# Half-shifted 128-bin convolutions, accumulators that begin with h, and 4 MB expert loads in a turned loop, on one core

## The chip, the cores and the metric

The kernel runs on one core of a Trainium2 chip; nothing else runs on the chip. The metric is device time in microseconds (us) of one execution, as the median over runs. Everything is float32 or made of exact bfloat16 or fp32r parts of it. The expert weights alone are 32 x 12 MB = 384 MB (402.65e6 bytes), all of which are read once.

## What is computed

One encoder layer over 256 tokens of width 1024: a normalised projection, a Hyena mixer (two gated long convolutions over the tokens) beside attention, then a mixture of 32 experts of which each token takes four. Cut to what this change touches:

```python
kern = jnp.concatenate([fwd, jnp.zeros((1, HYENA_ORDER, HYENA_WIDTH), f32), bwd[1:][::-1]], axis=0)
return kern / jnp.sum(jnp.abs(kern), axis=0, keepdims=True)      # (2L, order, width), L = 256
...
K = jnp.fft.rfft(kern, axis=0)
y = v.astype(jnp.float32)
for o, gate in enumerate((x1, x2)):
    Y = jnp.fft.rfft(y, n=2 * L, axis=1)
    conv = jnp.fft.irfft(Y * K[None, :, o, :], n=2 * L, axis=1)[:, :L]
    y = gate.astype(jnp.float32) * (conv + y * hyena_d[o].astype(jnp.float32))
...
m = sigmoid(gate_hyena) * (A @ w_hyena_up) + sigmoid(gate_attn) * (B @ w_attn_up)
h = x + m @ w_out
...
for each expert e:                                     # w1[e]: 1024 x 2048, w2[e]: 1024 x 1024
    hb = clamped_swiglu(xb @ w1[e] + b1[e])
    y[e] = hb @ w2[e] + b2[e]
out = h + sum over the chosen experts of gate * y[e]
```

## The kernel before

Five engines run side by side and hand over by semaphores, each in the order in which its code is written; SP (SyncE) issues nearly all loads.

**Front, up to about 258 us.** The projection `u @ w_in` is worked off in units of 1 MB. A unit is loaded by SP, rounded to fp32r by ACT (`round_unit`, L1086), its rest is taken by DVE (`rest_of_unit`, L432), and PE multiplies three split products (L629 to L631). Groups of these products, the transforms and the attention stand in one written order, `GROUPS`; group number n uses PSUM bank n % 8 (`BANK`), so PE can begin a group only when the bank's group before it has been copied out ("drained"). The names in this order that matter here: `nrm0`, `nrm1` (sums of the filters' absolute values), `kf..` (filter spectra), `z4` to `z11` (Hyena projections, called x10 to x21 where they are units), `fa..` and `fb..` (forward transforms of the two convolutions), `ia..` and `ib..` (the inverse ones), `pt..`, `pv..` (attention's probabilities turned and multiplied with v), `ga0` (first gate projection behind them), `gh..` (the gate projections of unit 11 and after, ahead of `fb`).

A convolution is a discrete transform of 511 points as matmuls with a table `basis` of cosines (r = 0) and sines (r = 1) over 256 bins, in two halves k of 128 bins, each contracted over 256 tokens in two halves t: 8 matmuls of 128x512 forward, 8 back. The filter spectra are made so too (L707). Before them, POOL makes sums and differences of the filter's two sides (L1758, L1760), ACT the absolute values, DVE adds them (`habs`, L1383 to L1385), and PE sums them over the partitions with a matrix of ones, which puts the norm on each of 128 rows (L700). DVE's `take_spectrum` then takes the reciprocal of that (L1434), scales each spectrum by it and by the bin's weight (L1440) and adds the skip weight `hyena_d` to the cosine half (L1444). `filter_product` (L1467 to L1475) multiplies spectra with 12 operations of 128x512.

**Expert loop, from 260 us.** An expert's weights are 12 chunks of 1 MB, 8 of w1 and 4 of w2. They go through a ring of 16 slots; SP fills the ring ahead (`first(...)`), and then waits, load by load, for the product that frees the slots it overwrites (`wait_used`: `chunk_used`, or `hidden_full` and `y_full` for an expert's last chunk of w1 and w2). w1 is loaded as four pairs of chunks (2 MB, two rows of w1 = 16 KB in a row per partition), w2 as four single chunks (1 MB, two rows of w2 = 8 KB). Eight turns of four experts each run in a hardware loop of `TURNS`: `hidden` (L932 the bias, L943 64 matmul records over 8 chunks), turned gates or a gather of a later expert's tokens (L911), `turn_hidden` (L953), `second` (L974), and after each second expert `combine` (L996), which adds two experts' results into the four PSUM banks `acc`. These banks are zeroed by matmuls of bf16 zeros (`zlhs`, L886) ahead of the loop. PE makes the first tokens' gather (`gather_first`, L921), the list of experts with over 64 tokens (`lp`, `ls`), and then enters the loop. Behind it DVE adds h (`xh`) to the four banks (L1718) and SP stores.

## Time and profile before

| | |
|---|---|
| median of 3 runs | 1186.68 us (1186.63 to 1187.86) |
| the profiled execution | 1190.74 us |
| its span (first to last instruction) | 1188.9 us |
| busy share of PE, DVE, ACT, POOL | 90%, 30%, 16%, 3% |
| moved by DMA in all | 436.21 MB, mean 367 GB/s |
| mean granted clock of TensorE | 0.987 of full speed |

Times of the trace are those of the profiled execution, counted from the start of its span; what lies outside the span is 1190.74 - 1188.9 = 1.84 us. A busy share is an average over stretches that have different limits: the front, in which engines hand work to each other, and the loop, in which PE and the DMA queue both seem full. An issue of a load by SP ("SPq") takes no time of the DMA engines; its data follow in the queue behind those of earlier loads.

### The profile page before, as it was taken

How to read it: one execution, taken by the hardware profiler on the slowest of the kernel's cores; microseconds unless marked ns; L12 is line 12 of the kernel's file. 1: busy time of each engine (PE TensorE's matmuls, PEld its weight loads, DVE VectorE, ACT ScalarE, POOL GpSimd, SP SyncE). 2: the span in 40 equal slices, each digit the busy share in tenths (PEclk: the TensorE clock that was granted, in tenths of full speed). 3: DMA queues.
4: the chain of work that ended last, by engine and by line, in shares of the span. 5: the costliest groups of instructions: out<-in, count | busy, mean ns of one | idle time of the engine just before them, and what ended most of it. 6: DMA issues, size and time to landing. Idle time of an engine off the chain costs nothing.

```text
span 1188.9 us, 14576 instructions
## 1 busy us (share of the span) xinstructions
PE 1075.8 (90%) x5824; PEld 519.1 (44%) x5825; DVE 350.8 (30%) x667; ACT 188.9 (16%) x277; POOL 36.5 (3%) x32
## 2 busy tenths in 40 slices
PE   5998999989999899899899989998998898989997
PEld 5766979863333333333333333333333333333332
DVE  5897654651221221212112121212121212121212
ACT  4433533450010101000100010001000100010000
POOL 1600001030000000000000000000000000000000
PEclk9998999989999999999999999999999999999999
DMA  9432539749999999999999999999999999999995
GB/s 290 142 89 66 183 104 323 309 177 429 424 426 427 425 426 428 425 425 429 424 426 428 425 424 429 425 426 428 424 426 428 424 426 428 424 426 428 424 426 207
DMA packets 63171, 436.21 MB, mean 367 GB/s; under 512 B 6928, under 2 KB 25449, under 8 KB 30313
## 3 DMA queue, kind: packets, MB, share of 16 engines
q1 hardware_dynamic: 62200, 433.70, 88.9%
q10 hardware_dynamic: 946, 2.17, 0.6%
q8 instruction: 17, 0.28, 0.1%
q14 instruction: 8, 0.07, 0.0%
HBM read 434.21 MB, written 1.05 MB: 366 GB/s over the span
## 4 chain that ended last, share of the span: by engine, by line
PE 65%; DMA 20%; DVE 8%; ACT 3%; issue 2%; DVEq 0%; SPq 0%; ACTq 0%
PE ps L943 27%; DMA ring<-in_expert_w 20%; PE ps L974 15%; PE ps L996 3%; PE ps L911 3%; ACT shared L1255 3%; PE ps L629 2%; PE ps L630 2%; PE ps L631 2%; PE ps L953 2%; DVE slot_parts L432 1%; PE ps L932 1%; DVE shared L1644 1%; DMA ring<-in_w_in 1%; PE ps L827 1%
## 5 line engine op out<-in xcount | busy, mean ns | idle before, releaser
L943 PE MATMUL ps<-ring,shared 128*64 128x512 f32 x2048 | 449.6, 593 | 17.6 <-DMA ring<-in_expert_w 17.6
L943 PEld LDWEIGHTS ps<-ring,shared 128*64 128x64 f32 x2048 | 146.3, 137 | 302.6 <-issue 258.8
L974 PE MATMUL ps<-ring,shared 128*64 128x512 f32 x1024 | 231.7, 606 | 11.5 <-ACT shared L1255 11.5
L1644 DVE TENSOR_SCALAR shared<-ps 128x512 f32<-128x512 f32 x32 | 22.1, 692 | 421.1 <-PE ps L943 421.1
L1265 ACT ACTIVATE shared<-shared 128x512 f32<-128x512 f32 x32 | 20.2, 632 | 751.6 <-DVE shared L1644 751.6
L974 PEld LDWEIGHTS ps<-ring,shared 128*64 128x64 f32 x1024 | 72.3, 139 | 152.1 <-issue 136.9
L1657 DVE COPY shared<-ps 64x512 f32<-64x512 f32 x32 | 21.8, 683 | 319.3 <-PE ps L974 319.3
L996 PE MATMUL ps<-shared 128*128 128x512 f32 x128 | 59.2, 605 | 12.5 <-DVE shared L1658 12.5
L629 PE MATMUL ps<-u_parts,slot_parts 128*128 128x256 f32 x224 | 66.4, 296 | 2.6 <-DVE slot_parts L432 1.1
L432 DVE TENSOR_TENSOR slot_parts<-ring,slot_parts 128x2048 fp32r<-128x2048 f32 x24 | 56.0, 2331 | 40.2 <-ACT slot_parts L1086 40.2
L630 PE MATMUL ps<-slot_parts 128*128 128x256 f32 x224 | 65.3, 292 | 0.0
L631 PE MATMUL ps<-u_parts,slot_parts 128*128 128x256 f32 x224 | 65.2, 291 | 0.0
L911 PE MATMUL ps<-sel,shared 128*128 128x128 bf16 x768 | 48.5, 219 | 16.2 <-ACT shared L1255 16.2
L1255 ACT COPY shared<-ps 128x512 f32<-128x512 f32 x82 | 47.9, 584 | 87.1 <-PE ps L953 33.5
L911 PEld LDWEIGHTS ps<-sel,shared 128*128 128x128 bf16 x768 | 43.0, 98 | 32.4 <-ACT shared L1255 19.4
L1086 ACT CAST slot_parts<-ring 128x2048 fp32r<-128x2048 f32 x24 | 45.7, 1904 | 48.3 <-PE ps L631 24.3
L953 PE MATMUL ps<-tab,shared 128*128 128x128 f32 x128 | 23.8, 308 | 28.5 <-ACT shared L1255 16.2
L629 PEld LDWEIGHTS ps<-u_parts,slot_parts 128*128 128x128 f32 x224 | 44.9, 201 | 4.3 <-issue 1.8
L630 PEld LDWEIGHTS ps<-slot_parts 128*128 128x128 f32 x224 | 45.0, 201 | 0.3 <-issue 0.2
L631 PEld LDWEIGHTS ps<-u_parts,slot_parts 128*128 128x128 f32 x224 | 44.9, 201 | 0.0
L996 PEld LDWEIGHTS ps<-shared 128*128 128x128 f32 x128 | 23.0, 189 | 49.0 <-issue 29.5
L953 PEld LDWEIGHTS ps<-tab,shared 128*128 128x128 f32 x128 | 17.7, 207 | 34.5 <-ACT shared L1255 34.5
(244 smaller groups left out, 807.7 us busy)
## 6 DMA issues: line engine op xcount, KB each, us to landing
ring<-in_expert_w SPq DMA_DIRECT2D x128, 2048.0 KB, 28.4
ring<-in_expert_w SPq DMA_DIRECT2D x128, 1024.0 KB, 31.3
ring<-in_w_in SPq DMA_DIRECT2D x17, 1024.0 KB, 5.8
ring<-in_w_out SPq DMA_DIRECT2D x4, 1024.0 KB, 8.7
ring<-in_w_hyena_up SPq DMA_DIRECT2D x2, 1024.0 KB, 8.1
ring<-in_w_attn_up SPq DMA_DIRECT2D x4, 512.0 KB, 13.2
xh<-in_x SPq DMA_DIRECT2D x2, 512.0 KB, 3.7
out<-xh SPq DMA_DIRECT2D x4, 256.0 KB, 2.7
```

Of the source, the lines that this page charges most:

```text
L432: eng.tensor_tensor(rest, unit_raw(n), rounded.bitcast(F32), ALU.subtract).then_inc(unit_lo[n % 2], 1)
L629: pe.matmul(out_, wlo[:, k, :], uhi[:, k, :], start=(k == 0), stop=False)
L630: pe.matmul(out_, whi[:, k, :], ulo[:, k, :], start=False, stop=False)
L631: mm = pe.matmul(out_, whi[:, k, :], uhi[:, k, :], start=False, stop=(k == KD - 1))
L911: mm = pe.matmul(bank[:, k * P:(k + 1) * P], parts[:, a, t, first_col:first_col + 2 * P - 1:2], sel[:, t, :], start=(t == 0 and a == 0), s ...
L943: mm = pe.matmul(hid[h * 64:(h + 1) * 64, b, :], cols[:, k, :], w[:, c * 512:(c + 1) * 512], start=False, stop=(k == 7), skip_group_check= ...
L953: mm = pe.transpose(tbk[:, i * P:(i + 1) * P], hact[:, i // 2, (i % 2)::2], ident)
L974: mm = pe.matmul(ybk[h * 64:(h + 1) * 64, :], lhs, w[:, kk, wd * 512:(wd + 1) * 512], start=False, stop=(f == 7), skip_group_check=True)
L996: pe.matmul(acc[t][w], gT[:, 2 * w + t, :], yab[:, w, :], start=False, stop=False, skip_group_check=True).then_inc(comb if t and w else ad ...
L1086: act.copy(unit_parts(n)[0], unit_raw(n)).then_inc(unit_hi, 1)
L1255: act.copy(dst, ps[:, bank, :]).then_inc(t_free, 1)
L1644: v.tensor_scalar(glu, hid[:, :, 0::2], LIMIT, None, ALU.min).then_inc(glu_ready, 1)
```

## The change

Two parts.

**Convolutions.** The length is made 512 with a half-shifted frequency (odd multiples of pi/512), so that 128 bins for even and odd tokens (f = 0, 1) suffice: even and odd tokens are transformed apart over the same 128 bins, and their sum and difference are the spectrum at a bin and at its mirror. PE needs 4 matmuls where it needed 8. The sum and the difference of the filter's sides come out of the filter matmuls directly, as POOL adds the weights beforehand (`wsum`); the sides' absolute sum is a maximum of absolute sum and difference. The norm is computed as one row (`nrm0`, `nrm1` with one output row), copied to SBUF by ACT (`nrow`), turned into a column by eight small matmuls (`cn`), and its reciprocal is multiplied into the short convolution's taps; the skip weight times the norm is added to the filter's first tap (`tap0_ready`) before the transform. New waits: PE's `cn` for `nrow_ready`, and `kf000` for `tap0_ready`.

```diff
-            pe.wait_ge(habs_ready, 1)
-            pe.wait_ge(pm_ready, 8)
+            pe.wait_ge(habs_ready, 2)
+            for o in range(2):
+                bk = begin(f"nrm{o}")
+                for f in range(2):
+                    mm = pe.matmul(bk[0:1, :], ones[:, 0:1], habs[:, f, o, :], start=(f == 0), stop=(f == 1))
+                end(mm, f"nrm{o}")
...
             def filter_spectrum(o):
-                end(pe.matmul(begin(f"nrm{o}"), ones, habs[:, o, :], start=True, stop=True), f"nrm{o}")
-                for k in range(2):
+                for f in (1, 0):
                     for r in range(2):
-                        g = f"kf{o}{r}{k}"
+                        g = f"kf{o}{r}{f}"
                         bk = begin(g)
-                        for t in range(2):
-                            src = fsum[:, t, o, :] if r == 0 else hk[:, t, o, 1, :]
-                            mm = pe.matmul(bk, basis[r][t][:, k * P:(k + 1) * P], src, start=(t == 0), stop=(t == 1))
-                        end(mm, g)
-
+                        if r == 0 and f == 0:
+                            pe.wait_ge(tap0_ready, 1)
+                        end(pe.matmul(bk, forward_of[r][f], hk[:, f, o, r, :], start=True, stop=True), g)
+
+            pe.wait_ge(nrow_ready, 1)
+            bk = begin("cn")
+            for j in range(8):
+                mm = pe.matmul(bk[:, j:j + 1], nrow[:, j * P:(j + 1) * P], ones[0:1, 0:1], start=True, stop=True)
+            end(mm, "cn")
...
             def forward(prefix, y):
 
-                for k in range(2):
+                for f in (1, 0):
                     for r in range(2):
-                        g = f"{prefix}{r}{k}"
-                        bk = begin(g)
-                        for t in range(2):
-                            mm = pe.matmul(bk, basis[r][t][:, k * P:(k + 1) * P], y[:, t, :], start=(t == 0), stop=(t == 1))
-                        end(mm, g)
+                        g = f"{prefix}{r}{f}"
+                        end(pe.matmul(begin(g), forward_of[r][f], y[:, f, :], start=True, stop=True), g)
...
-            for t in range(2):
-                bk = begin(f"ia{t}")
-                for n, (r, k) in enumerate([(r, k) for k in range(2) for r in range(2)]):
-                    mm = pe.matmul(bk, basis[r][k][:, t * P:(t + 1) * P], spec[:, r, k, :], start=(n == 0), stop=(n == 3))
-                end(mm, f"ia{t}")
+            for f in range(2):
+                bk = begin(f"ia{f}")
+                for r in range(2):
+                    mm = pe.matmul(bk, inverse_of[r][f], spec[:, r, f, :], start=(r == 0), stop=(r == 1))
+                end(mm, f"ia{f}")
```

VectorE's and ScalarE's part of it:

```diff
+            for o in range(2):
+                wait_filled(act, f"nrm{o}")
+            for o in range(2):
+                drains(act.copy(nrow[:, o * HW:(o + 1) * HW], ps[0:1, BANK[f"nrm{o}"], :]), f"nrm{o}")
+            for o in range(2):
+                wait_drained(act, f"nrm{o}")
+            act.copy(mark[:, 7:8], mark[:, 5:6]).then_inc(nrow_ready, 1)
...
+            def take_odd_part(prefix, count):
+
+                wait_filled(act, f"{prefix}10")
+                for r in range(2):
+                    g = f"{prefix}{r}1"
+                    act.copy(vodd[:, r, :], ps[:, BANK[g], :]).then_inc(drained[BANK[g]], 1)
+
...
+            for n, f in enumerate((1, 0)):
+                v.wait_ge(abs_ready, n + 1)
+                v.tensor_tensor(habs[:, f], absf[:, f, :, 0, :], absf[:, f, :, 1, :], ALU.max).then_inc(habs_ready, 1)
...
+            v.wait_ge(nrow_ready, 1)
+            link(v.tensor_tensor(drow, drow, nrow.rearrange("p (o n) -> p o n", o=2), ALU.mult))
+            v.tensor_tensor(hk[0:1, 0, :, 0, :], hk[0:1, 0, :, 0, :], drow, ALU.add).then_inc(tap0_ready, 1)
+            wait_filled(v, "cn")
+            drains(v.reciprocal(rn[:], ps[:, BANK["cn"], 0:8]), "cn")
+            wait_drained(v, "cn")
...
+                    g = f"kf{o}{r}0"
+                    wait_filled(v, g)
+                    wait_drained(v, f"kf{o}{r}1")
+                    v.tensor_tensor(kf[:, o, r, 0, :], ps[:, BANK[g], :], kodd[:, r, :], ALU.add)
+                    drains(v.tensor_tensor(kf[:, o, r, 1, :], ps[:, BANK[g], :], kodd[:, r, :], ALU.subtract), g)
...
+                for r in range(2):
+                    g = f"{prefix}{r}0"
+                    wait_filled(v, g)
+                    wait_drained(v, f"{prefix}{r}1")
+                    v.tensor_tensor(vboth[:, r, 0, :], ps[:, BANK[g], :], vodd[:, r, :], ALU.add).then_inc(both_ready, 1)
+                    drains(v.tensor_tensor(vboth[:, r, 1, :], ps[:, BANK[g], :], vodd[:, r, :], ALU.subtract), g)
+                v.wait_ge(both_ready, 2 * o + 2)
+                for r in range(2):
+                    wait_drained(v, f"{prefix}{r}0")
+                kr_, ks = kf[:, o, 0], kf[:, o, 1]
+                v.tensor_tensor(prod[:, 0], vboth[:, 0], kr_, ALU.mult)
+                link(v.tensor_tensor(prod[:, 1], vboth[:, 1], ks, ALU.mult))
+                link(v.tensor_tensor(realpart, prod[:, 0], prod[:, 1], ALU.subtract))
+                v.tensor_tensor(prod[:, 0], vboth[:, 0], ks, ALU.mult)
+                link(v.tensor_tensor(prod[:, 1], vboth[:, 1], kr_, ALU.mult))
+                v.tensor_tensor(spec[:, 0, 0, :], realpart[:, 0, :], realpart[:, 1, :], ALU.add).then_inc(spec_ready, 1)
+                v.tensor_tensor(spec[:, 0, 1, :], realpart[:, 0, :], realpart[:, 1, :], ALU.subtract).then_inc(spec_ready, 1)
+                link(v.tensor_tensor(prod[:, 0], prod[:, 0], prod[:, 1], ALU.add))
+                v.tensor_tensor(spec[:, 1, 0, :], prod[:, 0, 0, :], prod[:, 0, 1, :], ALU.add).then_inc(spec_ready, 1)
+                v.tensor_tensor(spec[:, 1, 1, :], prod[:, 0, 0, :], prod[:, 0, 1, :], ALU.subtract).then_inc(spec_ready, 1)
```

**Loop.** The four `acc` banks begin with h itself (`start_from_h`, fp32 matmuls of the identity with `xh`); w1 is loaded in pieces of 4 MB (four rows, 32 KB per partition) and w2 in two of 2 MB (16 KB), but the first w1 of expert 0 in two halves, and the last expert's w1 as 4, 2, 1 and 1 MB and its w2 in four single chunks. The loop is turned: expert 0's `hidden` lies ahead of it and each body finishes expert j and begins j + 1; the last turn is written out, the overflow list is made in the middle of expert 0's products, and the last expert's activation, combine and output copies are split in halves.

```diff
+
+            row, k = part // W1_ROWS * W1_ROWS * P, part % W1_ROWS
+            src = expert_w1[0, e, row:row + W1_ROWS * P, :].rearrange("(p k) n -> p k n", k=W1_ROWS)[:, k:k + count, :]
+            eng.dma_start(ring[:, slot * SLOT:(slot + count) * SLOT].rearrange("p (k n) -> p k n", k=count), src).then_inc(done, 16)
...
+            for k in (0, 2):
+                sp.wait_ge(chunk_used, k + 2)
+                load_w1(sp, 1, 4 + k, 2, k, loads_of(NSLOT)[0])
             with sp.Fori(0, TURNS - 1) as it:
...
-                    wait_used(it * GROUP + last // CHUNKS, it * (GROUP * 10) + 10 * (last // CHUNKS), last % CHUNKS)
+                    used = n - NSLOT + PIECES[n % CHUNKS] - 1
+                    wait_used(it * GROUP + used // CHUNKS, it * (GROUP * 10) + 10 * (used // CHUNKS), used % CHUNKS)
...
+            for k in (4, 6, 7, 8, 9, 10, 11):
+                n = NCH - CHUNKS + k
+                e, part = divmod(n - NSLOT + (k == 4), CHUNKS)
+                wait_used(e, 10 * e, part)
+                if k < 8:
+                    load_w1(sp, NE - 1, k, 2 if k == 4 else 1, n % NSLOT, tail_ld[k])
+                else:
+                    src = expert_w2[0, NE - 1, 2 * P * (k - 8):2 * P * (k - 7), :].rearrange("(p k) n -> p k n", k=2)
+                    sp.dma_start(ringw(n % NSLOT, 0, SLOT).rearrange("p (k n) -> p k n", k=2), src).then_inc(tail_ld[k], 16)
...
+            def start_from_h(t, w):
+
+                return pe.matmul(acc[t][w], ident, xh[:, t, w * 512:(w + 1) * 512], start=True, stop=False, skip_group_check=True)
...
+            start_from_h(0, 0)
+            start_from_h(0, 1)
+            start_from_h(1, 0)
...
+
+            wait_drained(pe, "lg")
             pe.wait_ge(hn_ready, 4)
             pe.wait_ge(sel_ready, 1)
             gather_first(0)
-
-            pe.wait_ge(over_ready, 1)
-            bk = begin("lp")
-            end(pe.matmul(bk[0:96, 0:1], tri16[0:96, 0:96], over[0:96, :], start=True, stop=True), "lp")
             wait_drained(pe, "rk")
             gather_first(1, ybk)
...
+            def wait_first_chunk(k):
+
+                if k in (0, 2):
+                    pe.wait_ge(first_ld[k // 2], 16)
+                elif k == 4:
+                    pe.wait_ge(t_free, 3)
+                    pe.wait_ge(loads_of(4)[0], 16)
+
+            products_of_hidden(0, wait_first_chunk, 2, xg[:, 0, :, 0:SLOTS], after={1: overflow_places, 3: overflow_lists})
+            start_from_h(1, 1).then_inc(comb, 1)
             pe.wait_ge(pad_rows, 2)
...
+            for j in range(GROUP - 1):
+                finish_expert(TURNS - 1, j)
+                hidden_of_next(TURNS - 1, j, j == 2)
+            pe.wait_ge(y_used, NE)
+            combine_one(0, False)
+            turn_half(0)
+            second(1, 1, CHUNKS * 3, None, NE, 10 * TURNS + 1, True)
+            pe.wait_ge(y_used, NE + 1)
+            pe.wait_ge(y_other, 1)
+            combine_one(1, True)
...
+                v.wait_ge(added, n_over * 3 + (3 * (NE // 2 - 1) + 2 * t + 1))
+                v.tensor_copy(xh[:, t, 0:512], ps[:, 2 * t, :]).then_inc(out_dve, 1)
```

How the order of the instructions moves. TensorE at the filter spectra of the first filter, before; the names in brackets are the semaphores that it waits for, `ps` is PSUM, `dft` the table:

```order
L700 MATMUL ps<-shared,tab 128x512 [waits in_dft,filter_sums_ready,bank_drained0,habs_ready,in_tab]
L707 MATMUL ps<-shared,dft 128x512 [waits bank_drained1]
L707 MATMUL ps<-shared,dft 128x512
L707 MATMUL ps<-ring,dft 128x512 [waits bank_drained2]
L707 MATMUL ps<-ring,dft 128x512
L707 MATMUL ps<-shared,dft 128x512 [waits bank_drained3]
L707 MATMUL ps<-shared,dft 128x512
L707 MATMUL ps<-ring,dft 128x512 [waits bank_drained4]
L707 MATMUL ps<-ring,dft 128x512
L629 MATMUL ps<-u_parts,slot_parts 128x256 [waits bank_drained5,unit_rest1]
```

After:

```order
L730 MATMUL ps<-shared,tab 1x512 [waits bank_drained2,habs_ready,in_tab]
L730 MATMUL ps<-shared,tab 1x512
L730 MATMUL ps<-shared,tab 1x512 [waits bank_drained3]
L730 MATMUL ps<-shared,tab 1x512
L746 MATMUL ps<-tab,ring 128x1 [waits bank_drained4,norm_row_ready,in_dft]
L746 MATMUL ps<-tab,ring 128x1 x7
L741 MATMUL ps<-ring,dft 128x512 [waits bank_drained5]
L741 MATMUL ps<-ring,dft 128x512 [waits bank_drained6]
L741 MATMUL ps<-ring,dft 128x512 [waits filter_tap_ready,bank_drained7]
L741 MATMUL ps<-ring,dft 128x512 [waits bank_drained0]
L658 MATMUL ps<-u_parts,slot_parts 128x256 [waits bank_drained1,unit_rest1]
```

Eight matmuls of the transform are four now; ahead of them stand the norms of both filters, with one output row, and the eight small `cn` matmuls (L746). PE waited once for other engines here and then ran through; now it waits at three places, for `habs_ready`, `norm_row_ready` and `filter_tap_ready`. The next projection (`L629` before, `L658` after) stands behind all of them.

VectorE at the product of the second convolution and the attention result behind it, before. This is the second half of bins; six rows of the same lines stand ahead of it for the first half:

```order
L1467 TENSOR_TENSOR shared<-ps,shared 128x512 [waits bank_filled5,spec_ready]
L1469 TENSOR_TENSOR shared<-ps,shared 128x512
L1471 TENSOR_TENSOR shared<-ps,shared 128x512 [waits bank_filled6]
L1472 TENSOR_TENSOR shared<-ps,shared 128x512 [waits dve_step]
L1473 TENSOR_TENSOR ring<-shared 128x512
L1475 TENSOR_TENSOR ring<-shared 128x512 [waits bank_drained6]
L1514 TENSOR_TENSOR mixer_rests<-ps,slot_parts 128x256 [waits attention_out_rounded,b1_parts_placed,spec_ready]
```

After, from the last of the four sums and differences on (L1662, L1663; `ring` holds the odd part that ACT copied):

```order
L1663 TENSOR_TENSOR shared<-ps,ring 128x512
L1668 TENSOR_TENSOR shared<-shared 128x1024 [waits bank_drained1,bank_drained0,even_and_odd_ready]
L1669 TENSOR_TENSOR shared<-shared 128x1024
L1670 TENSOR_TENSOR ring<-shared 128x1024 [waits dve_step]
L1671 TENSOR_TENSOR shared<-shared 128x1024 [waits dve_step]
L1672 TENSOR_TENSOR shared<-shared 128x1024
L1673 TENSOR_TENSOR ring<-ring 128x512 [waits dve_step]
L1674 TENSOR_TENSOR ring<-ring 128x512
L1675 TENSOR_TENSOR shared<-shared 128x1024
L1676 TENSOR_TENSOR ring<-shared 128x512 [waits dve_step]
L1677 TENSOR_TENSOR ring<-shared 128x512
L1714 TENSOR_TENSOR mixer_rests<-ps,slot_parts 128x256 [waits attention_out_rounded,b1_parts_placed]
```

The attention result's rest (L1514 before, L1714 after), which gives `pv0`'s bank back to PE for `ga0` (eight groups later in `GROUPS`, before and after), stays behind the whole product. Behind the four sums stand ten operations, six of them 1024 wide.

SyncE's loads in the loop, before; the first row is the end of an expert's turn:

```order
L557 ISA [waits y_full]
L557 DMA ring<-in_expert_w 128x4096
L484 REGISTER_ALU
L557 ISA [waits chunk_used]
L557 DMA ring<-in_expert_w 128x4096
L484 REGISTER_ALU
L557 ISA [waits chunk_used]
L557 DMA ring<-in_expert_w 128x4096
```

After, from the loads ahead of the loop:

```order
L578 ISA [waits chunk_used]
L578 DMA ring<-in_expert_w 128x4096
L578 ISA [waits hidden_full]
L578 DMA ring<-in_expert_w 128x4096
L578 ISA [waits y_full]
L578 DMA ring<-in_expert_w 128x8192
L503 REGISTER_ALU
L578 ISA [waits chunk_used]
L578 DMA ring<-in_expert_w 128x8192
L503 REGISTER_ALU
L578 ISA [waits chunk_used]
L578 DMA ring<-in_expert_w 128x4096
```

A piece of 4 MB (128x8192) waits for `y_full`, that is for the last product of an expert, or for the last of the four chunks that it overwrites.

## Rows read from the trace of the kernel before

**Rows 1.** The page, section 2: moved in each of 40 slices.
```profile
GB/s 290 142 89 66 183 104 323 309 177 429 424 426 427 425 426 428 425 425 429 424 426 428 425 424 429 425 426 428 424 426 428 424 426 428 424 426 428 424 426 207
```
**Rows 2.** Windows: us from the start, busy us per engine, PEclk, DMA share, GB/s.
```profile
267.00:1171.00 904.00, 820.08 (x4270) 312.56 (x4266) 166.81 (x376) 74.22 (x118) 0.00 (x0) 0.99 1.01 426
671.00:688.00 17.00, 16.27 (x78) 5.37 (x78) 1.63 (x3) 0.41 (x1) 0.00 (x0) 1.00 1.01 430
661.00:669.00 8.00, 7.84 (x31) 2.86 (x28) 2.67 (x4) 0.63 (x1) 0.00 (x0) 1.00 1.02 426
749.50:757.50 8.00, 6.46 (x50) 3.15 (x46) 2.67 (x4) 1.22 (x2) 0.00 (x0) 1.00 1.01 420
80.00:100.00 20.00, 14.73 (x52) 7.32 (x50) 19.51 (x29) 3.87 (x7) 0.00 (x0) 0.99 0.06 20
247.00:258.00 11.00, 8.08 (x43) 6.80 (x44) 4.66 (x27) 6.59 (x9) 0.00 (x0) 0.57 0.76 306
```
**Rows 3.** The page, section 6: kind of load, KB each, median us to landing.
```profile
ring<-in_expert_w SPq DMA_DIRECT2D x128, 2048.0 KB, 28.4
```
**Rows 4.** The chain that ended last: start, us, what; starts of turns.
```profile
260.12 13.75 PE ps L943 x64
...
372.42 13.76 PE ps L943 x64
...
831.52 13.76 PE ps L943 x64
...
949.58 13.76 PE ps L943 x64
```
**Rows 5.** The timeline of the loop's entry: start, us, engine, line, operation.
```profile
248.20 1.49 PE L886 MATMUL ps<-b1p,zlhs 128*128 128x512 bf16 x3 [0.22 <-issue]
...
252.76 3.76 PE L921 MATMUL ps<-shared 128*128 128x128 f32 x16 [1.19 <-DVE shared L1662]
...
256.39 2.20 PE L921 MATMUL ps<-shared 128*128 128x128 f32 x16
...
259.03 1.22 DVE L416 TENSOR_TENSOR shared<-shared 128x1024 f32<-128x1024 f32 x1
...
263.77 10.58 SPq L557 DMA_DIRECT2D ring<-in_expert_w  x6
```
**Rows 6.** Groups by line and form in 30 to 200.
```profile
L812 PE MATMUL ps<-dft,ring 128*128 128x256 f32 x32 | 7.1, 379 | 0.0
...
L758 PE MATMUL ps<-ring,dft 128*128 128x512 f32 x16 | 7.0, 592 | 0.0
...
L1434 DVE RECIPROCAL shared<-ps 128x512 f32<-128x512 f32 x2 | 6.7, 3352 | 0.0
...
L1440 DVE SCALAR_TENSOR_TENSOR shared<-ps,tab,shared 128x512 f32<-128x512 f32 x8 | 5.8, 749 | 0.2
...
L1467 DVE TENSOR_TENSOR shared<-ps,shared 128x512 f32<-128x512 f32 x4 | 2.8, 690 | 0.1
...
L1383 DVE TENSOR_TENSOR shared<-shared 128x1024 f32<-128x1024 f32 x1 | 2.3, 2319 | 0.0
```
**Rows 7.** The timeline around the query/key root and the rest of unit 6.
```profile
61.55 0.22 ACT L1140 ACTIVATE stat<-stat 128x20 f32<-128x20 f32 x1 [4.79 <-DVE stat L1401]
...
64.37 2.28 DVE L432 TENSOR_TENSOR slot_parts<-ring,slot_parts 128x2048 fp32r<-128x2048 f32 x1
```
**Rows 8.** The timeline around the gate projections, 133 to 170.
```profile
136.42 2.29 DVE L432 TENSOR_TENSOR slot_parts<-ring,slot_parts 128x2048 fp32r<-128x2048 f32 x1 [0.90 <-ACT slot_parts L1086]
...
163.43 0.78 DVE L1514 TENSOR_TENSOR mixer_rests<-ps,slot_parts 128x256 fp32r<-128x256 f32 x2
...
166.19 0.39 PE L629 MATMUL ps<-u_parts,slot_parts 128*128 128x256 f32 x1
```
**Rows 9.** The chain that ended last, and the timeline, at the kernel's end.
```profile
1163.45 3.65 PE ps L943 x16
...
1181.49 3.71 PE ps L996 x8
...
1185.23 0.69 DVE L1718 TENSOR_TENSOR xh<-ps,xh 128x512 f32<-128x512 f32 x1 [0.17 <-PE ps L996]
```

524 lines of the change are left out of this document (312 added, 212 removed).

## The prediction

> **What bounds the kernel now.** I read the page's sections 1 and 2 first. PE is busy 90% of the span, so a kernel bound by TensorE would be the first guess, but the GB/s line tells another story: from the tenth of 40 slices on it stands at 424 to 429 and never falls before the last [rows 1]. The windows say the same with more precision: over 904 us from 267 the DMA share is 1.01 and the queue moves 426 GB/s [rows 2]. Stretches in which only w1 moves (2 MB loads, 16 KB in a row per partition) show 430; the four in which only w2 moves (1 MB, 8 KB in a row) show 420 to 426, of which the lowest and the highest stand there. A load takes 28.4 us from issue to landing [rows 3], six times its own 4.9 us at that rate: it queues behind others. Last the chain: one turn of four experts takes 112.3 us at first (260.12 to 372.42), when the ring is ahead, and 118.06 later (831.52 to 949.58) [rows 4], when PE has caught up with the loads: 48 MB (50.3e6 bytes) at 426 are 118.1. So from the first load behind the 16 that are preloaded to the last landing the kernel is 368 MB (385.9e6 bytes) / 426 = 906 us of DMA. The rest is the part before that load (263.77 [rows 5]) and the tail behind the last one. An edit counts only if it moves one of these three.
>
> **The changes up to the first gather: about -6.**
> Filters and first convolution. VectorE loses three sums of some 2.2 us (the first stands in [rows 6]) for two 1024-wide maxima at the 1.22 of the row of L416 [rows 5]: -4.3. Per filter it loses a reciprocal (3.35), four operations of 0.75 and two more of 0.75, 7.85, and gets four of 0.69 instead: twice -5.1. New are two one-partition operations 1024 wide and two tiny ones, +2.9. The product (L1467 to L1475) has 12 x 0.69 = 8.3, of which successive ones overlap by a little (7.6), and gets 8 of 0.6 and 6 of about 1.17: 11.9, +4.3 each time. PE loses half of its transform matmuls. An fp32 matmul leaves two records of together 0.88 (L758: 16 records in 7.0); 16 records go for the two filters and 8 for fa, -7.0 and -3.5, against two row matmuls and two norm sums more, each of 512 columns, +3.7. But the spectra wait for two new things: the norm row, which ScalarE copies behind the query/key root, and the first filter tap, behind a rest_of_unit on VectorE. I put these stalls at 1.7 and 3.9 (that root ran at 61.55 and this rest to 66.65 [rows 7]; one-partition copies, two operations of 1.2 and the matmuls ahead of them make the rest); behind them on PE stands the projection x10, so PE waits in full. PE's work: -7.0 - 3.5 + 3.7 = -6.8; + 5.6 = -1.2; and of the 5.3 that PE idled in 80 to 100 [rows 2], where it waited for VectorE ahead of the first product, I let 4.2 go. At the end of x21: -5.4. These 4.2 hang on VectorE having less to do to the end of that product: -4.3 - 10.2 + 2.9 + 4.3 = -7.3.
> First inverse (ia). Its 16 matmuls take 7.0 and become 8: -3.5. The softmax chain of VectorE and ScalarE moves with x21 alone, though, and the rest of unit 11, which ends at 138.7 (136.42 + 2.29 [rows 8]) 1.4 before its projection begins, is then late by some 2.1: -6.5 at the end of the projections.
> Second convolution. fb saves 3.5 on PE, but PE then comes to ga0 (166.19 [rows 8]) and there it must have pv0's bank back, which L1514 drains, which VectorE does only after the product; that is now 4.3 longer and starts with copies of ScalarE. From the end of the projections I count 16.9 to ga0, where it was 14.9: +2.0. PE stands idle where the saving was. Second inverse (ib): 32 matmuls in 7.1 [rows 6], half the columns: -3.4, of which I give 2 back, as behind such an idle stretch the granted clock fell: 0.57 over 247 to 258 [rows 2]. Together -6; bounds -12 (no stall shows) and 0 (all double).
>
> **Entry of the loop: +3.9.** Three zeroing matmuls (1.49 [rows 5]) become three fp32 matmuls with h. The trace has the same kind in L996, four matmuls in 8 records and 3.71 [rows 9], so 0.93 each at full clock and 1.85 at half: three take 2.8 or 5.5. The mean granted clock here is 0.57 [rows 2]; as such matmuls keep PE busier I take 4.9, and the rank sums behind them, which began at 251.2, start 1.9 late. Back come the overflow lists and b1's products, which lie between the second gather's end (258.59) and the first expert at 260.12 and leave a copy of 0.6 there, -1.0, and a gather at full clock (2.20 against 3.76), -1.4: -0.5, bounds -2.5 and +2.
> Then the loads. The first released slots are taken as before, about 3.5 behind the first product. Until the end of expert 0 four loads of 2 MB can be issued, at 3.5, 7, 10.4 and 13.9; at 4.9 each they last to 25.0. The next is w1 of expert 2 in one piece of 4 MB, whose fourth slot comes free with expert 0's last product, at 27.7. Before, the pair needed only w2's first two chunks. With 1.8 from issue to data the queue is empty for some 4.4: one hole that nothing gives back, as all behind it is DMA. At expert 1 I count 3.3 us of margin, later more. +4.4; bounds 0 and 9.
>
> **Rate of the queue: -10.** Loads now have 32 KB (w1) and 16 KB (w2) in a row per partition. Take a fixed cost per row: 16 KB at 430 and 8 KB at 423 (between the two rows of w2) give 1/430 - 1/423 = -3.85e-5, hence 433.6 for 32 KB and 430 for 16 KB. 255.9e6 bytes of w1 and 130.0e6 of w2 took 595.0 + 307.4 (902 of the 906) and take 590.1 + 302.4: -9.9. Bounds: 0 (the rate is the queue's) and -15 (w1 gains twice what the fixed cost says). The Trainium skill (DMA: Bandwidth & Descriptors, Specifications) gives a fabric ceiling of 435 GB/s; that would allow at most 906 - 887 = 19 us here, an estimate from that page alone.
>
> **Tail: -1.2.** The last w1 pair lands at 1163.45, the span ends at 1188.9: 25.4 [rows 9]. Now w1's last chunk comes alone, but PE still has the 4 MB piece's products to do, so chunk 7 is done 4.0 behind its landing; the first combine (3.7) then lies under the split activation, turn and second product take 7.6, copies, one combine and the store 9: 24.3. The added instructions of the copies are off the path.
>
> PE's turn of 112.3 loses two waits for a combine, and stays below the new 50.3e6/432 = 116.5: the loop stays with the queue.
>
> Sum: -6.0 - 0.5 + 4.4 - 9.9 - 1.2 = -13.2. The profiled execution had 1190.74 (span 1188.9), 4.06 above the median; 1190.74 - 13.2 - 4.06 = **1173.5**.
>
> **The rivals.**
> *The rate stays.* 426 is the queue's rate whatever the row: for it speaks that w1 and w2 differ by 0 to 2%, scarcely more than the windows of w2 among themselves. Then 1183.4; if rows are cut at 16 KB so that only w2 gains (5.0), 1178.4. The Trainium skill (HBM Reference, Specifications (TRN2)) says that a core that streams alone gets about 425 GB/s, bounded by its 16 engines; by that rule the time is that 1183.
> *The stalls of the front don't show.* The tap and norm waits and the one for L1514 lie beside projections: front -12, entry -1.5: -20.2, 1166.5. For it: VectorE has 11.6 us less to do before the first product. Against: both waits have x10 queued behind.
> *Slower: longer rows slow the queue.* Partitions then read at a pitch of 32 KB instead of 16. The other terms give 3.3, so it decides below 906 us x 426 / 909.5 = 424.5 GB/s, and the kernel is slower by over 0.2% below 423.3. At w2's lowest 420 for all: 919.1, +12.9, 1196.3. Against: in this trace the longer row is the faster. [...]
> *The queue empties again.* If the 4 MB piece also comes late for experts 1 to 3, up to three more holes of 4.4: 1186.7, no change. Against: my margin of 3.3.
>
> **How the numbers follow.** Forecast 0.55, rate stays or is cut 0.17, stalls don't show 0.15, slower queue 0.09, more holes 0.04. The likeliest case gives 1173.5. The range, 1160 to 1185, leaves out the slow queue, most of the holes and the far ends. A change of 0.2% (2.4 us) is what can be told from none. Faster: 0.55 + 0.15 + 0.13 of the 0.17; same: 0.04 + 0.03 + 0.01; slower: 0.09.
>
> **What would show it.** In the changed trace: PE's last transform of x21's time near 109; idle PE of about 4 us before ga0; the first hidden product near 253.6; one stretch with no GB/s about 279 to 283, and none after it; windows of w1 alone at 433 and of w2 alone at 430; the end 24 us behind the landing of w1's last chunk. I am wrong if the w1 windows stand at 430 or below, if holes return with every expert, or if turns of the late loop don't fall from 118 to about 116.5.

## The result and the profile after

| | before | after |
|---|---|---|
| median (lowest to highest), executions | 1186.84 us (1185.40 to 1189.80), 20 | 1180.04 us (1177.46 to 1188.07), 20 |
| ratio, 95% interval | | 0.9948 [0.9936, 0.9959] |
| the profiled execution | 1190.74 | 1178.06 |
| its span | 1188.9 | 1176.2 |

The change makes the kernel faster by 6.2 us by the ratio (4.9 to 7.6 by its interval; the medians differ by 6.8) where 13.2 were forecast; 1180.0 lies inside the range of 1160 to 1185, and far from its centre of 1173.5. Two things have to be seen before the parts are compared.

**The two profiled executions are not two typical ones.** Between them the time differs by 12.7, almost the forecast. But the profile of before, at 1190.74, is slower than any of the twenty executions in the table, and that of after is one of its fastest. A second profiled execution of the kernel before, unchanged, took 1186.26 with a span of 1184.4 (it was expected to end its router at 243 to 245, and did at 243.3); below, "before, again" is this one, and the differences are taken against it.

**The executions of after fall into two groups.** Fifteen of the twenty took 1177.5 to 1181.3, with a mean granted clock of 0.983 to 0.990, and five 1186.2 to 1188.1, at 0.980 or 0.981, with nothing in between. Before has one spread. The upper group is as slow as before; the first experiments say what it is.

The loop after, first in the page (section 2, moved in each of 40 slices):

```profile
GB/s 279 110 120 73 178 215 223 307 227 369 431 437 430 429 429 428 429 437 431 430 429 429 428 435 433 431 429 429 428 430 436 431 430 429 429 428 436 432 419 235
```

then in windows from its first product to 300 and behind it, and two windows inside the first of them (us, PE, PEld, DVE, ACT, POOL busy, PEclk, DMA share, GB/s):

```profile
254.12:300.00 45.88, 42.44 (x235) 16.72 (x234) 11.74 (x27) 7.81 (x11) 4.27 (x2) 1.00 0.83 343
300.00:1150.00 850.00, 773.52 (x3992) 297.72 (x3994) 155.44 (x351) 68.31 (x108) 0.00 (x0) 0.99 1.00 430
278.00:280.00 2.00, 2.00 (x12) 0.74 (x10) 0.00 (x0) 0.00 (x0) 0.00 (x0) 1.00 0.47 188
280.00:282.00 2.00, 2.00 (x14) 0.81 (x12) 0.27 (x1) 0.00 (x0) 0.00 (x0) 1.00 0.00 0
```

and the same two stretches of before, again:

```profile
256.04:300.00 43.96, 39.99 (x225) 16.42 (x222) 14.43 (x28) 6.87 (x9) 4.26 (x2) 1.00 0.90 374
300.00:1150.00 850.00, 771.41 (x3984) 293.01 (x3986) 156.32 (x356) 69.26 (x109) 0.00 (x0) 1.00 1.01 426
```

The 426 of [rows 2] is 430 now. In the first 46 us the queue moves less than before: at 278 it runs dry, and at 280 to 282 nothing moves at all. A queue that ran at its later rate from the first product on would have needed 45.88 x 343/430 = 36.6 us for what it moved, so it is 9.3 behind; before it is 43.96 x (1 - 374/426) = 5.4 behind. The hole costs 3.9 us.

The end of the chain of after (start, us, what), which answers to [rows 4]:

```profile
839.87 3.63 PE ps L1065 x8
...
956.73 3.63 PE ps L1065 x8
...
1094.81 28.37 DMA ring<-in_expert_w
1123.22 7.09 PE ps L988 x32
...
1157.79 1.92 PE ps L1073 x8
...
1169.13 2.00 PE ps L1073 x7
```

A late turn takes 116.86 where it took 118.06. The last wait for data ends at 1123.2; from there PE works off two experts without one. The last `hidden` is a single run of 64 records, 13.73 long (before it was cut by a wait for the last pair), and the combines at the end are 1.9 and 2.0 where 3.71 stood.

The front of after (PE from the timeline, and one row of VectorE; L746 is `cn`, L741 the filter spectra, L793 is `ia`'s transform, L768 `fb`, L848 `ib`, L910 the router, L926 `start_from_h`, L974 the first gather, L988 the first hidden product):

```profile
62.25 1.91 PE L746 MATMUL ps<-tab,ring 1*128 1x1 f32 x16 [1.52 <-issue]
...
68.78 1.96 PE L741 MATMUL ps<-ring,dft 128*128 128x512 f32 x4 [1.03 <-DVE ring L1625]
...
105.57 3.59 PE L793 MATMUL ps<-ring,dft 128*128 128x512 f32 x8
...
142.39 3.59 PE L768 MATMUL ps<-ring,dft 128*128 128x512 f32 x8
...
159.14 1.41 DVE L1714 TENSOR_TENSOR mixer_rests<-ps,slot_parts 128x256 fp32r<-128x256 f32 x4
...
159.70 0.55 PE L658 MATMUL ps<-u_parts,slot_parts 128*128 128x256 f32 x1 [5.43 <-DVE mixer_rests L1714]
...
184.35 1.84 PE L848 MATMUL ps<-dft,ring 128*128 128x128 f32 x15
...
237.73 2.09 PE L910 MATMUL ps<-dft,shared 128*128 128x32 f32 x10
239.63 5.47 PE L926 MATMUL ps<-xh,tab 128*128 128x512 f32 x6
...
246.49 7.71 PE L974 MATMUL ps<-shared 128*128 128x128 f32 x32 [0.64 <-DVE shared L1868]
254.12 2.37 PE L988 MATMUL ps<-ring,shared 128*64 128x512 f32 x10
```

and of before, again (L1760 is GpSimd's difference of the filter's sides, L700 the norm, and L758, L732, L812, L873, L921 and L943 stand in the same places as above):

```profile
53.62 3.19 POOL L1760 TENSOR_TENSOR ring<-ring 128x512 f32<-128x512 f32 x1
...
57.03 2.04 PE L700 MATMUL ps<-shared,tab 128*128 128x512 f32 x2 [4.13 <-issue]
...
110.61 1.88 PE L758 MATMUL ps<-ring,dft 128*128 128x512 f32 x4
...
147.41 7.03 PE L732 MATMUL ps<-ring,dft 128*128 128x512 f32 x16
...
185.41 1.89 PE L812 MATMUL ps<-dft,ring 128*128 128x256 f32 x8
...
241.29 2.02 PE L873 MATMUL ps<-dft,shared 128*128 128x32 f32 x16
...
248.04 3.75 PE L921 MATMUL ps<-shared 128*128 128x128 f32 x16 [1.19 <-DVE shared L1662]
...
251.66 3.04 PE L921 MATMUL ps<-shared 128*128 128x128 f32 x16
...
256.04 8.35 PE L943 MATMUL ps<-ring,shared 128*64 128x512 f32 x38
```

Where the time went, stage by stage, from these starts (the first hidden product is expert 0's first product, L943 and L988):

| stage | before, again | after | difference | forecast |
|---|---|---|---|---|
| to the first inverse (`ia`) | 110.61 | 105.57 | -5.0 | -5.4 |
| from there to `fb` | 36.80 | 36.82 | 0.0 | -1.1 |
| from `fb` to `ib` | 38.00 | 41.96 | +4.0 | +2.0 |
| from `ib` to the router's end | 57.90 | 55.47 | -2.4 | -1.4 |
| to the first hidden product | 12.73 | 14.30 | +1.6 | -0.5 |
| to the end of the span | 928.4 | 922.1 | -6.3 | -6.7 |
| sum | 1184.4 | 1176.2 | -8.2 | -13.1 |

The loop gave what was forecast, to 0.4 us. The front with the entry gave 1.9 of 6.5 in this execution, one of the quick ones of after (2.0 below its median; before, again was 0.6 below its own, hence 8.2 - 2.0 + 0.6 = 6.8). In a quarter of the executions it gave less than nothing.

### The profile page after: what moved, and what is told of

Read it like the earlier page. It is cut to its first block, busy times and chain, and to the rows that moved or that the text cites. A ratio compares the mean times of both kernels' runs of the same rounds, so it can differ in the third digit from the quotient of the medians.

```text
span 1176.2 us, 13972 instructions
## 1 busy us (share of the span) xinstructions
PE 1064.3 (90%) x5773; PEld 514.8 (44%) x5773; DVE 344.3 (29%) x667; ACT 196.3 (17%) x295; POOL 28.4 (2%) x26
## 4 chain that ended last, share of the span: by engine, by line
PE 57%; DMA 30%; DVE 7%; ACT 3%; issue 1%; SPq 0%; DVEq 0%; ACTq 0%
DMA ring<-in_expert_w 30%; PE ps L988 24%; PE ps L1043 12%; PE ps L1065 5%; ACT shared L1423 2%; PE ps L658 1%; PE ps L660 1%; PE ps L659 1%; PE ps L964 1%; PE ps L1009 1%; DVE slot_parts L451 1%; DMA ring<-in_w_in 1%; PE ps L935 1%; PE ps L864 1%; PE ps L974 1%
## 5 line engine op out<-in xcount | busy, mean ns | idle before, releaser
L988 PE MATMUL ps<-ring,shared 128*64 128x512 f32 x2048 | 452.7, 597 | 30.8 <-DMA ring<-in_expert_w 30.5
L988 PEld LDWEIGHTS ps<-ring,shared 128*64 128x64 f32 x2048 | 148.1, 138 | 315.7 <-issue 263.9
L658 PE MATMUL ps<-u_parts,slot_parts 128*128 128x256 f32 x224 | 65.7, 294 | 9.5 <-DVE mixer_rests L1714 5.4
L1065 PE MATMUL ps<-shared 128*128 128x512 f32 x120 | 55.5, 605 | 0.0
L964 PE MATMUL ps<-sel,shared 128*128 128x128 bf16 x720 | 45.9, 220 | 10.3 <-ACT shared L1423 10.3
L964 PEld LDWEIGHTS ps<-sel,shared 128*128 128x128 bf16 x720 | 41.2, 114 | 25.4 <-issue 13.1
L658 PEld LDWEIGHTS ps<-u_parts,slot_parts 128*128 128x128 f32 x224 | 44.5, 199 | 11.6 <-issue 6.8
```

The costliest lines, as they stand in the source:

```text
L658: pe.matmul(out_, wlo[:, k, :], uhi[:, k, :], start=(k == 0), stop=False)
L964: mm = pe.matmul(bank[:, k * P:(k + 1) * P], parts[:, a, t, first_col:first_col + W1_ROWS * (P - 1) + 1:W1_ROWS], sel[:, t, :], start=(t = ...
L988: mm = pe.matmul(hid[h * 64:(h + 1) * 64, b, :], cols[:, k, :], w[:, c * 512:(c + 1) * 512], start=False, stop=(k == 7), skip_group_check= ...
L1065: pe.matmul(acc[t][w], gT[:, 2 * w + t, :], yab[:, w, :], start=False, stop=False, skip_group_check=True).then_inc(comb if t and w else ad ...
```

## The experiments

| | what | median (range), executions | ratio, 95% | in an upper group |
|---|---|---|---|---|
| after | | 1180.04 (1177.46 to 1188.07), 20 | 0.9948 [0.9936, 0.9959] | 5 |
| conv_only | convolutions alone | 1192.35 (1182.52 to 1194.77), 12 | 1.0016 [0.9994, 1.0038] | 7 |
| loop_only | loop alone | 1180.31 (1179.88 to 1182.07), 5 | 0.9944 [0.9931, 0.9957] | 0 |
| short_rows | after, rows of 16 and 8 KB | 1192.13 (1184.56 to 1196.09), 12 | 1.0021 [0.9999, 1.0042] | 7 |
| no_hole | after, one piece in halves | 1185.16 (1177.21 to 1187.34), 12 | 0.9966 [0.9949, 0.9984] | 8 |
| before_again | before, unchanged | 1186.26, 1 | | |
| pool_pieces | after, GpSimd's sums in 8 | 1188.57 (1176.75 to 1191.25), 12 | 1.0001 [0.9983, 1.0020] | 10 |
| filler | after, two matmuls more | 1179.98 (1178.42 to 1182.41), 6 | 0.9931 [0.9917, 0.9946] | 0 |
| straight | after, gather reads a straight row | 1176.13 (1175.22 to 1183.30), 5 | 0.9898 [0.9883, 0.9913] | 1 |
| before_idle | before, five more sines (2.2) ahead of the second | 1191.35 (1187.55 to 1195.31), 11 | 1.0029 [1.0016, 1.0043] | about 5 |
| conv_filler | conv_only and filler | 1184.99 (1183.78 to 1187.13), 10 | 0.9980 [0.9971, 0.9989] | 0 |
| loop_straight | loop_only, no_hole, straight | 1175.57 (1174.64 to 1177.16), 4 | 0.9902 [0.9887, 0.9916] | 0 |
| best | after, filler, straight, no_hole | 1175.31 (1173.47 to 1176.49), 4 | 0.9892 [0.9878, 0.9906] | 0 |

Each ratio is against executions of before on the same chip, whose medians were 1186.8 to 1187.4. Where a version has two groups, its median says mostly how many executions fell into the upper one, so the groups are compared: the middle (the median within a group) of after's fifteen lower executions is 1179.29, that of its upper five 1187.17.

### The two halves: conv_only and loop_only

`conv_only` is before with the transforms, spectra and products of after, and before's loads, zeroed accumulators and loop. `loop_only` is the reverse; its core:

```diff
-            for k in range(2):
-                start_zeroing(0, k)
+            start_from_h(0, 0)
+            start_from_h(0, 1)
...
+    W1_ROWS, W2_ROWS = 4, 4
```

> The kernel before with the convolution half of the change alone (loop, loads and accumulators as before). The profile of the changed kernel reaches the end of the router 8.2 us earlier than before (239.8 against 248.0). Theory A, that the front's gain goes through to the end since the queue only starts earlier: about -8 us against before, ratio 0.993. Rival B, that part of it is lost at the loop's entry: -4 to -5. The prediction on record had -6 for it.

> The kernel before with the loop half alone: h in the accumulators, turned loop, 4 MB and 2 MB loads, small ends. Terms read from the changed kernel's profile: entry +2.3, hole in the queue +4, tail -1.6. Theory A, that longer rows give the queue only about 3 us between medians: +1 to +3 against before. Rival B, that they give the 9 to 10 of the prediction: -4 to -5.

Both expectations missed. `conv_only` has neither its -8 nor its -4 to -5, and `loop_only` gained 6.7 by the ratio where at most 5 was expected. The whole gain is the loop's: 0.9944 alone, 0.9948 with the convolutions. `conv_only` gains nothing: five executions at 1182.5 to 1185.9 and seven at 1191.7 to 1194.8. Lower group against lower group, the convolutions are worth 1.9 without the loop half (1185.54, before 1187.43) and 1.0 with it (1179.29, `loop_only` 1180.31). The profiled execution of `conv_only` is of the upper group, and it shows what that group is (timeline at the filter's last matmuls, and a window behind them):

```profile
30.32 1.13 PE L683 MATMUL ps<-shared,ring 65*128 65x512 f32 x2 [1.31 <-ACT ring L1131]
...
32.00:50.00 18.00, 18.00 (x38) 8.02 (x37) 11.27 (x14) 4.67 (x5) 6.00 (x4) 0.53 0.10 36
```

PE waits 1.31 us for ScalarE's second sine, and then runs for 18 us at the lower of its two clock levels, 1.2 GHz, though it is busy all the time. `ia` begins at 115.07. The window of after from 30 on stands at the upper level, 2.4 GHz, behind the same wait:

```profile
30.64 1.13 PE L708 MATMUL ps<-shared,ring 65*128 65x512 f32 x2 [1.32 <-ACT ring L1244]
...
30.00:50.00 20.00, 19.36 (x106) 13.48 (x107) 13.69 (x17) 10.96 (x12) 7.99 (x8) 1.00 0.32 100
```

So the wait is there in either case, and the clock falls behind it in some executions. The six profiled executions of versions with after's convolutions and no filler agree: `conv_only`, `short_rows` and `straight`, with PEclk 0.50 to 0.53 over 32 to 50, are of upper groups, and after, `no_hole` and `pool_pieces`, with 1.00 there, of lower ones. The wait is new. It comes from GpSimd, whose sum and difference of the filter's weights now stand here; the second of them lies across VectorE's argument of the sine (after, timeline):

```profile
22.15 3.36 POOL L1979 TENSOR_TENSOR shared<-ring 65x1024 f32<-65x1024 f32 x1 [21.73 <-DMA ring<-in_filt_b]
...
25.59 2.51 POOL L1981 TENSOR_TENSOR ring<-ring 65x1024 f32<-65x1024 f32 x1
...
25.87 2.37 DVE L1513 TENSOR_SCALAR shared<-shared 64x256 f32<-64x256 f32 x1
```

and in before, again the same operation has GpSimd idle beside it, and the filter's matmuls no wait:

```profile
25.30 0.29 DVE L1316 TENSOR_SCALAR shared<-shared 64x256 f32<-64x256 f32 x1
...
30.65 1.65 POOL L1736 CAST shared<-shared 128x512 bf16<-128x512 f32 x1 [16.44 <-DMA shared<-in_expert_b]
...
28.59 7.03 PE L679 MATMUL ps<-ring 65*128 65x512 f32 x16
```

An operation of 0.29 takes 2.37; it begins 0.28 behind GpSimd's L1981 and ends 0.14 behind its end. The first of GpSimd's two (L1979) held up nothing that PE waits for. The Trainium skill (SBUF — State Buffer, SBUF: two separate sides) says that VectorE, in operations of certain kinds, and GpSimd take one pair of ports in turn, each for a whole instruction. The trace agrees with it here: VectorE's operation ends with GpSimd's.

### Is it that wait? filler, before_idle, pool_pieces, conv_filler

`filler` lays work of PE over the wait, `before_idle` makes the wait in the kernel before, and `pool_pieces` tries to shorten the hold:

```diff
# filler (conv_filler: the same in conv_only), ahead of the filter's matmuls
...
+            spare = begin("h00")
+            for _ in range(2):
+                pe.matmul(spare, ident, tab[:, 0:512], start=True, stop=True)
# before_idle, ahead of ScalarE's second sine
+            for n in range(5):
+                act.activation(h2e[0:FHID, :], farg, ACT.Sin).then_inc(delay, 1)
+                act.wait_ge(delay, n + 1)
# pool_pieces
-            pool.tensor_tensor(wsum, wf, wb, ALU.add).then_inc(w3_ready, 1)
+            for n in range(4):
...
+                pool.tensor_tensor(wsum[:, o, cols], wf[:, o, cols], wb[:, o, cols], ALU.add).then_inc(w3_ready, 1)
...
```

> The changed kernel with two fp32 matmuls more ahead of the filter matmuls, whose results are overwritten: they fill TensorE's 1.3 us of idle time there and cost up to 0.6 us. Theory F, that this idle time sets off the half clock: no late group, all executions within 1177 to 1182, median 1179.5. Rival G: a quarter to a half of the executions at 1186 to 1188 as in the changed kernel.

> The kernel before with five more sines in ScalarE's queue (results overwritten) ahead of the second one of the filter, so that TensorE stands 1 to 2 us ahead of the filter matmuls, where it ran through before. Theory F (idle time at this place sets off the long half clock): half-clock stretch of 14 to 20 us behind the filter matmuls in a part of the executions, which gives a late group at 1194 to 1197 beside one at 1187 to 1190. Rival: nothing but the delay itself, all executions 1 to 2 us later than before.

> The changed kernel with GpSimd's sum and difference of the filter weights in eight pieces of 256 columns instead of two of 1024. Theory F: in the changed kernel these two (3.4 and 2.5 us) hold up VectorE's scaling of the second filter argument (2.37 us where it took 0.29 before), TensorE then stands 1.3 us ahead of the filter matmuls, and in a quarter to a half of the executions its clock falls to half for some 17 us there, which costs 8 us. With pieces VectorE waits at most one piece: its operation under 1.2 us, 1 us gained in each execution, the late group of executions (1186 to 1188) rare or gone: median 1178, all within 1176 to 1182. Rival G: the late group has another cause and stays.

> The kernel before with the convolution half alone and the two filling matmuls of the earlier experiment. Early executions of the convolution half had 1182.5 to 1185.9, late ones 1191.7 to 1194.8. Theory F: the late ones are gone, median 1185 to 1186, that is 1 to 2.5 us faster than before and not the 8 that two single profiles suggested. Rival: if the half is worth 8, then 1179 to 1180.

With the filler there is no upper group: 0 of 6 in after and 0 of 10 in the convolutions alone, where 5 of 20 and 7 of 12 had been in it. In the profile of `conv_filler` the two matmuls (1.88 us) stand where PE would have waited, as ScalarE's second sine ends only at 31.15, and the window behind is at full clock:

```profile
29.72 1.88 PE L678 MATMUL ps<-tab 128*128 128x512 f32 x4
...
32.00:50.00 18.00, 18.00 (x101) 12.44 (x100) 12.99 (x15) 9.18 (x10) 6.82 (x5) 1.00 0.28 89
```

The profiles of `filler` and `best` can't show this: PE had been at the lower clock before (0.57 and 0.63 over 24 to 28) and came to the filler, at 31.18 and 30.88, when the sine was already done (31.10 and 30.86). For these two the times speak. Such an earlier low stretch makes a smaller difference of its own: the six executions of `filler` lie in threes, 1178.4 to 1178.6 and 1181.4 to 1182.4, and its profiled one, with that stretch, is the slowest.

The median of `filler`, 1179.98, is that of after, since the two matmuls cost the others something too (after's fifteen lie around 1179.29); in `conv_filler`, 1192.35 becomes 1184.99. The reverse holds too. Five sines in the kernel before give PE this wait, and in the profiled execution (1194.14) this stretch:

```profile
28.04 2.21 ACT L1121 ACTIVATE ring<-ring 64x256 f32<-64x256 f32 x5 [4.62 <-DVE ring L1323]
...
30.75 3.13 PE L680 MATMUL ps<-ring 65*128 65x512 f32 x5 [1.26 <-ACT ring L1123]
...
32.00:46.00 14.00, 14.00 (x28) 7.18 (x27) 11.88 (x16) 5.09 (x5) 8.47 (x7) 0.51 0.18 61
```

Its eleven executions go from 1187.6 to 1195.3, five of them from 1193.0 on, where the 21 of before beside them end at 1189.5. The groups that were expected, 1187 to 1190 and 1194 to 1197, are there but not cleanly parted: five executions lie at 1187.6 to 1189.7, five at 1193.0 to 1195.3, and one between, at 1191.4. Over all versions that have the wait in after's or the convolutions' front and no filler, 38 of 73 executions were in the upper group; of those without the wait or with the filler, none of 29.

`pool_pieces` missed. The short pieces no longer hold the argument long (0.71 for 2.37), but now later pieces delay the three operations behind it, which take 2.67 together where they took 1.32; PE's wait ahead of L708 is still 1.18, and 10 of 12 executions are in the upper group:

```profile
26.01 0.71 DVE L1513 TENSOR_SCALAR shared<-shared 64x256 f32<-64x256 f32 x1
26.75 2.67 DVE L1515 SCALAR_TENSOR_TENSOR ring<-shared,ring 64x256 f32<-64x256 f32 x3
```

What it costs: `ia` begins at 115.1 to 115.3 in the three profiled executions with the half clock (`conv_only`, `short_rows`, `straight`) and at 105.4 to 106.6 in the three of after's front without it; in whole times the upper five of after are 7.9 above the fifteen (1187.17 and 1179.29).

### The loads: short_rows and no_hole

`short_rows` keeps the 4 and 2 MB pieces and reads them with 16 and 8 KB in a row per partition, as before; `no_hole` issues the piece behind the first hole (expert 2's first 4 MB) as two of 2 MB, each when its own slots are free:

```diff
# short_rows
...
-                src = expert_w1[0, ds(e, 1), P * part:P * (part + W1_ROWS), :]
-                return src.rearrange("o (p k) n -> p (o k) n", k=W1_ROWS)
+                src = expert_w1[0, ds(e, 1), P * part:P * (part + 4), :]
+                return src.rearrange("o (g p k) n -> p (o g) k n", g=2, k=2)
...
# no_hole
...
+            wait_used(0, 0, 9)
+            load_w1(sp, 2, 0, 2, 8, first_ld[0])
+            wait_used(0, 0, 11)
+            load_w1(sp, 2, 2, 2, 10, loads_of(24)[0])
...
```

> The changed kernel with its 4 MB and 2 MB loads, but each made of groups of two rows, so 16 KB (w1) and 8 KB (w2) in a row per partition as before; the gathers read every second column instead of every fourth. Theory A (rows matter little, about 3 us): the queue loses 3, the first gather wins 1 to 3 back: same as the changed kernel within 2 us. Rival B (rows give 9 to 10): 6 to 9 us slower than the changed kernel, so level with the kernel before. First gather: 32 matmul records in about 4.4 to 6 us instead of 7.7 if the column step is what makes them slow; 7.7 if it is not.

> The changed kernel with expert 2's first 4 MB piece in two halves, of which the first waits only for the first two chunks of expert 0's w2. The hole in the queue at 279 to 282 goes: 4 us faster than the changed kernel, if nothing gives the hole back later, as the prediction says. Rival: the queue is not what sets the end at the median, then no change.

`short_rows` moves 426 again, as before, with pieces as large as after's:

```profile
300.00:1150.00 850.00, 769.21 (x3959) 295.51 (x3956) 155.98 (x352) 68.81 (x108) 0.00 (x0) 0.99 1.01 426
```

So it is the row, not the size of a load, that makes 430. From its first product (261.51) to the end of its span (1193.5) it takes 932.0, where after takes 922.1: +9.9, the forecast's own number. By the rounded windows alone, 385.9e6 bytes at 426 and at 430 differ by 8.5, and the rounding leaves about 1 us at either rate, so 8.5 and 9.9 are much the same answer. The times agree, group against group: the middle of the lower five is 1185.3, 6.0 above after's, that of the upper seven 1193.5, 6.4 above, and the gather, as seen below, is 3.7 shorter in `short_rows`, which makes 9.7 and 10.1. In `no_hole` the two windows where the queue had run dry are nearly full:

```profile
278.00:280.00 2.00, 2.00 (x12) 0.66 (x10) 0.00 (x0) 0.00 (x0) 0.00 (x0) 1.00 0.92 393
280.00:282.00 2.00, 2.00 (x12) 0.74 (x10) 0.00 (x0) 0.00 (x0) 0.00 (x0) 1.00 0.98 287
```

and from the first product (255.74) to the end (1175.4) are 919.7, 2.4 less than after's 922.1. That is less than the 4 expected. Over 255.74 to 300 the queue moves 364 GB/s, which by the sum above is 6.8 behind, where after is 9.3 and before, again 5.4: closing the hole gives back 2.5 of the 3.9. In whole times it is less still. Eight of the 12 executions fell into the upper group; the middle of the lower four is 1178.6, 0.7 below after's, that of the upper eight 1185.5, 1.7 below.

### The gather: straight

After w1's rows come four to a partition, so the gather reads `hn` with a column step of four (before: two). In `straight` GpSimd writes `hn` in the gather's order when it makes it, and the gather reads 128 columns in a row:

```diff
-                        mm = pe.matmul(bank[:, k * P:(k + 1) * P], hn[:, t, first_col:first_col + W1_ROWS * (P - 1) + 1:W1_ROWS],
+                        mm = pe.matmul(bank[:, k * P:(k + 1) * P], hn[:, t, kk * P:(kk + 1) * P],
```

> The changed kernel with the normalised h written by GpSimd in the order in which the gathers read it, so that a gather's weights are 128 neighbouring columns instead of every fourth. With every second column the first gather's 32 records took 4.0 us, with every fourth 7.7. Theory: 4.0 or less, 3.7 to 4 us gained ahead of the first load of the queue and nothing given back: -3.7 against the changed kernel in executions of the early group (1175 instead of 1179). Rival: GpSimd's strided writing takes longer than 0.6 us an operation more and ends later than the router, which eats the gain.

The 32 records take 3.81 instead of 7.71, at the same clock (1.00 in after over 246 to 254, and in `straight` over 255 to 260):

```profile
256.09 3.81 PE L972 MATMUL ps<-shared 128*128 128x128 f32 x32 [0.64 <-DVE shared L1866]
```

and the median falls by the same 3.9, from 1180.04 to 1176.13; of that, 3.2 is the difference of the lower groups (1176.1 and 1179.3), and its one upper execution is 3.9 below after's upper middle. `short_rows`, whose step is two, has 4.01 there. By form, the weight loads of this gather (the form PEld takes in after and in `short_rows`; busy and mean ns):

```profile
L974 PEld LDWEIGHTS ps<-shared 128*128 128x128 f32 x32 | 7.5, 328 | 1.1 <-issue 1.1
```
```profile
L973 PEld LDWEIGHTS ps<-shared 128*128 128x128 f32 x32 | 3.8, 196 | 1.1 <-issue 1.1
```

In `straight` the same group has a mean of 192. A step of two costs next to nothing, one of four doubles the gather.

### Put together: loop_straight and best

> The loop half alone with its hole in the queue closed and h normalised in the gathers' order, convolutions as before. Loop half alone 1180.3 (no late executions), hole -2.1, gather -3.9: 1174.5, all executions within 1173 to 1177. If the convolution half is worth 1 to 2 us without its late executions, this is as fast as any version with it.

> Both halves with the two filling matmuls, the hole closed and h in the gathers' order. From the filler's 1180.0: -2.1 - 3.9 = 1174.0, no late group; theory F and the sum of the terms. Rival: the terms overlap (what the gather gains is waited for elsewhere), 1176 or more.

`best` is the fastest version, 1175.31, 11.9 below before by the medians and 12.8 by the ratio. But `loop_straight`, which has before's convolutions, is at 1175.57: with the filler in, the new convolutions are worth nothing that can be told. Their first hidden products are at 253.71 (`best`) and 253.42. Both fall short of their expectations, 1174.0 and 1174.5: the hole (2.1) and the gather (3.9) were to give 6.0 on `filler` and on `loop_only`, and gave 4.7 on each. Without the loop half `conv_filler` had 2.4 on before (0.9980 [0.9971, 0.9989]). Between the two figures for the convolutions, 0.3 and 2.4 us, these runs don't decide: the intervals of `best` and `loop_straight` leave room for a difference of some 2 us.

## Why the prediction was wrong

13.2 us were forecast and 6.2 measured. The terms of the loop held. What failed are terms of the front and of the entry, which had -6.5 together and gave -1.9 in an execution of the lower group, and about +6.0 in one of the upper.

**What bounds the kernel: right.** The chain of the end passes through a wait for the queue late in the loop (the last ends at 1159.3 in before, again and at 1123.2 in after), and the sum over its three parts, what lies ahead, the flow and the tail, closes.

**Rate, hole, tail: right.** Rate -9.9: 9.9 by `short_rows`, 8.5 by the windows. The forecast's rates, 433.6 and 430, make 432 over both kinds of load, and 430 was measured; the forecast and the measurement also start from different sums for before (902 and 906 us). The rate of w1 alone could not be told from that of w2 in the trace of after, so the forecast's 433 and 430 stay open, and so does whether w1 gained at all: a w1 that stays at 430 and a w2 that comes up to it also make 430. Hole +4.4: +3.9 by the flow up to 300, of which `no_hole` gave back 2.4. It lay at 278 to 284, where it was put, and did not come back. Late turns 116.86 for 116.5. Tail -1.2: of the loop's -6.3, a hole of 3.9 with a rate of -8.5 leaves -1.7, and with -9.9 it leaves -0.3; the forecast lies between. The combine at the end was priced at 3.7 and takes 2.0; its matmuls contract 64 rows where the earlier ones contract 128.

**Entry, -0.5: wrong, +1.6.** `start_from_h` was priced at 4.9 and took 5.47 (2.82 in `loop_only`, where the clock was up). Up to the gather the entry lost the 1.9 that were forecast (6.67 from the router's end, 4.73 in before, again). What failed is the term "a gather at full clock (2.20 against 3.76), -1.4": I took the gather's length from before, and the change alters how it reads. Its step goes from two to four, and 32 records take 7.71 for the 4.40 that this term meant. Undone in `straight`, this alone is worth 3.9 us in the trace and 3.2 between the lower groups.

**The front, -6: wrong, -3.5 in an execution of the lower group, and about +4.4 in one of the upper (7.9 more).** Three steps failed.

(1) GpSimd was not priced. The text costs what VectorE and PE lose and get, and has no term for the two new GpSimd operations (3.36 and 2.51 us), of which the second holds VectorE for 2.1 us on the one chain that PE waits for there. The wait itself is 1.3 us; the half clock that can follow costs 7.9 more, in a quarter of after's executions.

(2) "Of the 5.3 that PE idled in 80 to 100, I let 4.2 go": -5.4 came out as -5.0 at `ia`, but by luck. In before, again PE is busy for 18.11 of these 20 us, not 14.73 [rows 2]:

```profile
80.00:100.00 20.00, 18.11 (x67) 9.71 (x66) 19.51 (x31) 6.43 (x10) 0.00 (x0) 1.00 0.17 52
```

There were 1.9 to win there. After's window has 18.32 busy; the idle time hardly moved. What did go is a wait that the forecast doesn't name: in before, again PE stands 4.13 ahead of the norm (L700). The profile names no releaser for it. By the code L700 waits for GpSimd's eight sums and differences, and the last of them ends at 56.81, 0.22 ahead of L700's start; in before, where the wait was only 0.89, PE starts 0.21 behind that end (55.83). After has no such operations and no wait there. These GpSimd operations are also of the kind that stretches: 128x512 takes 1.30 at 39 to 43 and 2.13 to 3.36 from 43.5 on, beside VectorE's sums (L1383 to L1385) and its rests of units. And the two new stalls, priced at 1.7 and 3.9, are 1.52 (`cn`, L746) and 1.03 (the tap, L741). So the sum has 4.2 that mostly didn't come, 2.9 too much for the tap, and leaves out a gain of up to 4.1 and a loss of 1.3, both through GpSimd.

With the filler, `ia` begins only 2.0 to 3.0 ahead of before, again (107.66 to 108.61 in three profiled executions).

(3) The wait at `ga0`. I forecast idle time of about 4 there and got 5.43 in one piece [<-DVE mixer_rests L1714], with the mechanism as written: VectorE comes to `pv0`'s rest only behind the longer product. Up to `ga0` that is +2.4 for the +2.0 forecast (17.31 from `fb`, 14.86 in before, again). What I left out is what PE does behind it: the clock stands at 0.88 of full speed around this wait (it was 1.00 over 147 to 166 in before, again), so the projections behind it start at the lower level, 0.41 a record instead of 0.28 up to 163.0, which makes the other 1.5:

```profile
145.00:160.00 15.00, 9.08 (x68) 6.12 (x67) 14.73 (x18) 6.73 (x15) 0.00 (x0) 0.88 0.32 104
```

From `fb` to `ib` this makes +4.0 for the +2.0 I gave it. I had priced a low clock at `ib` instead, where PEclk is 1.00 (184 to 192): that stage gained 2.4 for the 1.4 forecast.

**The base.** I took the one profile's 4.06 above the median as something that lies on both sides and drops out. It didn't mislead the total, but it did the parts. Before's profiled execution had two half-clock stretches that before, again has not: one over 24 to 28 (PEclk 0.57), with which the filter's first matmul came 2.2 later (30.84 and 28.59), and one in the very place that I was pricing (PEclk 0.54 over 100 to 107, 1.00 in before, again):

```profile
100.00:107.00 7.00, 6.76 (x34) 6.79 (x35) 5.57 (x11) 1.54 (x4) 0.00 (x0) 0.54 0.01 2
```
```profile
100.00:107.00 7.00, 7.00 (x60) 7.00 (x60) 5.79 (x11) 2.45 (x3) 0.00 (x0) 1.00 0.10 18
```

**Range and rivals.** The bounds of 0 for the front and +2 for the entry hold what the lower group shows. The rivals of a slower queue, of a rate that stays at 426 (or at the 425 or so that this rival cites; 430 was measured) and of holes with every expert are refuted. Its variant in which only w2 gains is not refuted by the rate, but its 5.0 is less than the 8.5 to 9.9 measured. "The stalls of the front don't show" is refuted as well: they show, and a new one besides. No rival spoke of a cause that acts in some executions only.

**Open.** Why the clock falls behind the same wait of 1.3 us in one execution and not in the next; `before_idle` shows that the convolutions are not needed for it, and nothing here tells more. That GpSimd's sums release L700 was read from the code and from the ends of its operations, and no run moved them. Whether the upper group of `after` can be removed by moving GpSimd's sums away from the sine, rather than by filling PE, was not tried. The cause of the 4.0 between `fb` and `ib` was read from the trace and not tested by an experiment.

## What to carry to other kernels

Price what an idle engine gets and loses, too: an operation on GpSimd is free only if VectorE has nothing on a critical chain beside it, and one that goes away may have been what PE waited for. Where a layout changes, re-price every reader of it, weight loads first. And before a profiled execution is used as a base, check that its stages are those of a typical one: PE idled 6.7 us over 50 to 100 in one execution of before and 6.0 in the other, but 5.3 of it stood in 80 to 100 in the first and 1.9 in the second, behind a half-clock stretch worth 2.2 us that only the first had.

## What the hardware did that I had not expected

- Behind a wait of 1.2 to 1.3 us, with PE busy on both sides of it, PE ran 14 to 18 us at 0.50 to 0.53 of full clock in some profiled executions (`conv_only`, `short_rows`, `straight`, `before_idle`), without idle time in them, and at full clock in others of the same front (after). By their times, 38 of 73 executions lost these 8 us. With two filling matmuls of 1.88 us it was none of 20.
- fp32 weights of 128 columns loaded at a column step of four take 328 ns, at a step of two 196 ns and without one 192 ns; 32 matmul records of the gather take 7.71, 4.01, and 3.81 for a step of one.
- The queue moves 430 GB/s with rows of 32 and 16 KB per partition and 426 with rows of 16 and 8 KB, whatever the size of a load.
- A TENSOR_SCALAR of 64x256 on VectorE takes 0.29 us alone and 2.37 beside a GpSimd difference of 2.51 that began ahead of it. In the other direction, GpSimd's sums of 128x512 take 1.30 and, with VectorE's 1024-wide sums beside them, 2.13 to 3.36 (before, again).
